# Gelu, gates and diagonals by four picks, two tables fetched in turns of four rows, the selection in four parts

### Which function is being tuned?

```python
def chunk(hc):                                    # 128 tokens
    q = (hc @ w_query).reshape(PEER_CHUNK, PEER_HEADS, 2, D_KEY // 2)
    s = jnp.einsum('chpd,hpnd->chpn', q, sub_keys)
    s_top, i_top = lax.top_k(s, PEER_TOPK)        # 16 of 128 keys, in each of two halves
    cand = s_top[:, :, 0, :, None] + s_top[:, :, 1, None, :]
    ...
    best, pos = lax.top_k(cand, PEER_TOPK)        # 16 of the 256 pairs
    eid = jnp.take_along_axis(cand_id, pos, axis=-1)
    gate = jax.nn.softmax(best, axis=-1)
    u = jnp.take(u_tab, eid, axis=0)              # a row of 1024 for each token, head and pick
    act = jax.nn.gelu(jnp.einsum('chkd,cd->chk', u, hc)) * gate
    v = jnp.take(v_tab, eid, axis=0)
    return jnp.einsum('chk,chkd->cd', act, v)
```

### What does the change do?

The work on a head's sixteen picks is cut into four groups (`QUAD` = 4). VectorE makes four dots and the gates of these four, four times over. ScalarE makes the gelu of four, waits for their gates and writes their four diagonals; its exponentials for the selection stand behind the third group. The steps of the selection are those of before in the same order but for one cast (`sidf`), which moves up; they are cut into four parts, each with a short head between the dots and the gates of a group and the rest behind these gates. GpSimd issues the gathers in turns: four rows of u, four of v. The slots stay eight and eight. A diagonal may be written again as soon as the matmuls of the same pick of the head before are done, where before all sixteen of that head had to be; the semaphores `u_free` and `v_free` become `dot_done` and `uv_free`. In the first head of a layer, four u and eight v are issued ahead of the end of the queries as before, then four u, and then the turns; the second head's gathers come behind all of the first's.

The selection's functions are only cut in two each (`halves_top` and `halves_rest`, `second_top` and `second_rest`, `pairs_top` and `pairs_rest`, `keys_top` and `keys_rest`), and the diff of their bodies is left out here: a `_top` is, in this order, the two MAX8 of the scores, the two MAX8 of what is left, the MAX8 of the pairs with the cast of `sidf`, and the two bit operations on `pos` with their cast.

```diff
 ARENA = 22760
-UB, VB = 8, 8
+SLOTS, QUAD = 8, 4
+QUADS = 16 // QUAD
...
         eid_moved = sem("eid_moved")
         idx_ready = sem("idx_ready")
-        u_in = [sem(f"u_in{i}") for i in range(UB)]
-        v_in = [sem(f"v_in{i}") for i in range(VB)]
-        u_free = sem("u_free")
-        v_free = sem("v_free")
+        u_in = [sem(f"u_in{i}") for i in range(SLOTS)]
+        v_in = [sem(f"v_in{i}") for i in range(SLOTS)]
+        uv_free = sem("uv_free")
+        dot_done = sem("dot_done")
...
                             pe.wait_ge(diag_ready, i * 32 + (pick0 + k + 1))
-                            pe.wait_ge(v_in[k % VB], i * (32 * 16 // VB) + 16 * ((pick0 + k) // VB + 1))
+                            pe.wait_ge(v_in[k % SLOTS],
+                                       i * (32 * 16 // SLOTS) + 16 * ((pick0 + k) // SLOTS + 1))
                             for h in range(2):
                                 last = mm(wbank(g)[:, h * 512:(h + 1) * 512], dg[:, k, :],
-                                          vbuf[:, k % VB, h * 512:(h + 1) * 512], start=False, stop=False,
+                                          vbuf[:, k % SLOTS, h * 512:(h + 1) * 512], start=False, stop=False,
                                           skip_group_check=True)
-                            last.then_inc(v_free, 1)
+                            last.then_inc(uv_free, 1)
                     head_pairs(pe, t, n, weigh)
...
                             select_in(par, i, t, i + (4 * (q0 + t) + 1))
-                        act.wait_ge(u_free, i * 32 + (UB + 16 * (head + 1)))
-                        A(gel[:, par, :], dots[:, par, :], ACT.Gelu_apprx_tanh).then_inc(gelu_done, 1)
-                        act.wait_ge(act_ready, i * 2 + (head + 1))
-                        act.wait_ge(v_free, i * 32 + (VB + 16 * head))
-                        for k in range(TOPK):
-                            A(dg[:, k, :], K("ident"), ACT.Copy, scale=actv[:, par, k:k + 1])\
-                                .then_inc(diag_ready, 1)
-                        if nxt:
-                            select_gate(i, head + 2)
+                        for qd in range(QUADS):
+                            a, b = QUAD * qd, QUAD * (qd + 1)
+                            act.wait_ge(dot_done, i * 32 + (SLOTS + 16 * head + b))
+                            A(gel[:, par, a:b], dots[:, par, a:b], ACT.Gelu_apprx_tanh).then_inc(gelu_done, 1)
+                            act.wait_ge(act_ready, i * (2 * QUADS) + (QUADS * head + qd + 1))
+                            act.wait_ge(uv_free, i * 32 + (16 * head + b))
+                            for k in range(a, b):
+                                A(dg[:, k, :], K("ident"), ACT.Copy, scale=actv[:, par, k:k + 1])\
+                                    .then_inc(diag_ready, 1)
+                            if nxt and qd == 2:
+                                select_gate(i, head + 2)
                     head_pairs(act, t, n, weights)
...
         def _(pool):
-            pool.sem_inc(u_free, UB)
-            pool.sem_inc(v_free, VB)
...
                         pool.nop(nofuse=True)
-                    def fetch(i, par, bufs, tab, free, arrive, a, b):
+                    def fetch_u(i, par, a, b):
                         for k in range(a, b):
-                            pool.wait_ge(free, i * 32 + (128 * q + 16 * par + k + 1))
+                            pool.wait_ge(dot_done, i * 32 + (128 * q + 16 * par + k + 1))
                             pool.nop(nofuse=True)
                             nc.gpsimd.indirect_dma_start(
-                                bufs[k % len(bufs)], None, tab,
+                                ub[k % SLOTS], None, w["u_tab"],
                                 bass.IndirectOffsetOnAxis(ap=ixf[:, par, k:k + 1], axis=0))\
-                                .then_inc(arrive[k % len(bufs)], 16)
-                    u = ub, w["u_tab"], u_free, u_in
-                    vv_ = [vbuf[:, k, :] for k in range(VB)], w["v_tab"], v_free, v_in
+                                .then_inc(u_in[k % SLOTS], 16)
+                    def fetch_v(i, par, a, b):
+                        for k in range(a, b):
+                            pool.wait_ge(uv_free, i * 32 + (128 * q + 16 * par + k + 1 + TOPK - SLOTS))
+                            pool.nop(nofuse=True)
+                            nc.gpsimd.indirect_dma_start(
+                                vbuf[:, k % SLOTS, :], None, w["v_tab"],
+                                bass.IndirectOffsetOnAxis(ap=ixf[:, par, k:k + 1], axis=0))\
+                                .then_inc(v_in[k % SLOTS], 16)
+                    def fetch(i, par, quads):
+                        for qd in quads:
+                            fetch_u(i, par, QUAD * qd, QUAD * (qd + 1))
+                            fetch_v(i, par, QUAD * qd, QUAD * (qd + 1))
                     if t == 0:
                         numbers(0, 0)
-                        fetch(0, 0, *u, 0, 4)
-                        fetch(0, 0, *vv_, 0, VB)
+                        fetch_u(0, 0, 0, QUAD)
+                        fetch_v(0, 0, 0, SLOTS)
                         filled(pool, s.query + PH - 1)
-                        fetch(0, 0, *u, 4, TOPK)
+                        fetch_u(0, 0, QUAD, 2 * QUAD)
+                        fetch(0, 0, (2, 3))
                         numbers(0, 1)
-                        fetch(0, 1, *u, 0, UB)
-                        fetch(0, 0, *vv_, VB, TOPK)
-                        fetch(0, 1, *u, UB, TOPK)
-                        fetch(0, 1, *vv_, 0, TOPK)
+                        fetch(0, 1, range(QUADS))
                     with pool.Fori(1 if t == 0 else 0, PH // 2) as i:
                         for par in range(2):
                             numbers(i, par)
-                            fetch(i, par, *u, 0, TOPK)
-                            fetch(i, par, *vv_, 0, TOPK)
+                            fetch(i, par, range(QUADS))
         @block.vector
...
                 for par in range(2):
                     dve.wait_ge(sel_full[1], 4 * q0 + 1)
-                    select(0, 4 * q0, par, 4 * q0, TOPK * par, [first_scores(s, par, p_) for p_ in range(2)])
+                    st = Steps(0, 2 * SEL_STEPS * 4 * q0, par)
+                    sc = [first_scores(s, par, p_) for p_ in range(2)]
...
                     def weights(i, par, nxt):
                         head = 8 * q + par
-                        for k in range(TOPK):
-                            dve.wait_ge(u_in[k % UB], i * (32 * 16 // UB) + 16 * ((16 * head + k) // UB + 1))
-                            V.tensor_tensor_reduce(ub[k % UB], ub[k % UB], xn[:, t, :], 1.0, 0.0,
-                                                   ALU.mult, ALU.add, dots[:, par, k:k + 1]).then_inc(u_free, 1)
-                        dve.wait_ge(gelu_done, i * 2 + (head + 1))
-                        V.tensor_tensor(actv[:, par, :], gel[:, par, :], gate[:, bass.ds(i * 32 + par * 16, TOPK)],
-                                        ALU.mult).then_inc(act_ready, 1)
+                        it, pair = i + (4 * q + 1), 4 * q + 1
+                        st = Steps(i, 2 * SEL_STEPS * pair, par)
+                        sc = [ring[2 * par + p_][:, 0:NK] for p_ in range(2)]
+                        at = 2 * TOPK + TOPK * par
+                        def quad_dots(qd):
+                            for k in range(QUAD * qd, QUAD * (qd + 1)):
+                                dve.wait_ge(u_in[k % SLOTS],
+                                            i * (32 * 16 // SLOTS) + 16 * ((16 * head + k) // SLOTS + 1))
+                                u = ub[k % SLOTS]
+                                V.tensor_tensor_reduce(u, u, xn[:, t, :], 1.0, 0.0, ALU.mult, ALU.add,
+                                                       dots[:, par, k:k + 1]).then_inc(dot_done, 1)
+                        def quad_gates(qd):
+                            a, b = QUAD * qd, QUAD * (qd + 1)
+                            dve.wait_ge(gelu_done, i * (2 * QUADS) + (QUADS * head + qd + 1))
+                            V.tensor_tensor(actv[:, par, a:b], gel[:, par, a:b],
+                                            gate[:, bass.ds(i * 32 + (par * 16 + a), QUAD)],
+                                            ALU.mult).then_inc(act_ready, 1)
+                        quad_dots(0)
                         if nxt:
-                            select(i, 4 * q + 1, par, i + (4 * q + 1), 2 * TOPK + TOPK * par,
-                                   [ring[2 * par + p_][:, 0:NK] for p_ in range(2)])
+                            halves_top(st, par, it, sc)
+                        quad_gates(0)
+                        if nxt:
+                            halves_rest(st, par, it, sc)
+                        quad_dots(1)
+                        if nxt:
+                            second_top(st)
+                        quad_gates(1)
+                        if nxt:
+                            second_rest(st)
```

(12 more changed lines are left out.)

38 lines of the change are left out of this document (22 added, 16 removed).

### What did one profiled run look like?

How to read it: one execution, slowest core, us unless ns; L and a number is a source line. 1 busy time by engine, 2 the same in 40 slices (tenths; PEclk the granted TensorE clock), 3 DMA queues, 4 the chain that set the end, 5 groups by cost and what they waited for, 6 DMA issues and landing times. The chain is left out here.

```text
span 4160.9 us, 34138 instructions
## 1 busy us (share of the span) xinstructions
PE 3060.9 (74%) x9132; PEld 1699.2 (41%) x9132; DVE 2165.5 (52%) x4984; ACT 716.4 (17%) x1779; POOL 1672.1 (40%) x1616
## 2 busy tenths in 40 slices
PE   7699986666556666566667895655665689997998
PEld 5354442222222222222224664222222266765676
DVE  6888535555656555665546415565655432223223
ACT  1230011111112111112112211111211021014101
POOL 0200005677767667777660004777766600000000
PEclk9899998888878888887888997877888899998899
DMA  5136519999999999999991146999999823432243
GB/s 226 62 108 226 191 38 343 345 342 341 348 346 350 341 346 350 354 351 346 348 348 55 41 157 254 334 351 335 356 349 348 328 116 149 154 142 96 91 152 116
DMA packets 243614, 1037.47 MB, mean 249 GB/s; under 512 B 27056, under 2 KB 27184, under 8 KB 225200
## 3 DMA queue, kind: packets, MB, share of 16 engines
q0 software_dynamic: 221184, 805.40, 52.8%
q1 hardware_dynamic: 22320, 230.70, 14.7%
HBM read 1034.94 MB, written 1.05 MB: 249 GB/s over the span
## 5 line engine op out<-in xcount | busy, mean ns | idle before, releaser
L1019 PE MATMUL wide<-arena 128*128 128x512 f32 x3072 | 1426.3, 628 | 883.8 <-ACT arena L1361 883.8
L1019 PEld LDWEIGHTS wide<-arena 128*128 128x128 f32 x3072 | 616.7, 203 | 1665.4 <-issue 1354.2
L1541 POOL DMA_INDIRECT arena<-in_v_tab,arena x768 | 785.9, 1023 | 434.9 <-PE wide L1019 305.3
L1966 DVE CUSTOM_DVE_ANT_0 arena<-arena,xn 128x1024 f32<-128x1024 f32 x384 | 469.5, 1225 | 738.8 <-DMA arena<-in_u_tab,arena 730.0
L1966 DVE CUSTOM_DVE_ANT_0 hT_b<-hT_b,xn 128x1024 f32<-128x1024 f32 x384 | 470.0, 1225 | 118.8 <-DMA hT_b<-in_u_tab,arena 109.3
L1541 POOL DMA_INDIRECT hT_b<-in_u_tab,arena x384 | 460.2, 1199 | 137.8 <-issue 115.3
L1541 POOL DMA_INDIRECT arena<-in_u_tab,arena x384 | 379.2, 988 | 146.3 <-issue 102.1
L1102 PE MATMUL ring<-hT_b,wbuf 128*128 128x256 f32 x1536 | 343.8, 383 | 2.4 <-ACT hT_b L1373 2.4
L1356 ACT ACTIVATE arena<-arena 128x16 f32<-128x16 f32 x48 | 10.4, 216 | 1884.6 <-DVE arena L1966 1884.6
L1102 PEld LDWEIGHTS ring<-hT_b,wbuf 128*128 128x128 f32 x1536 | 295.1, 192 | 62.1 <-issue 23.2
L1531 POOL COPY arena<-arena 128x16 uint32 (+1 forms) x48 | 10.3, 215 | 663.5 <-DVE arena L1936 663.2
(11 more groups left out here) (260 smaller groups left out, 2944.4 us busy)
## 6 DMA issues: line engine op xcount, KB each, us to landing
wbuf<-in_w_ffn SPq DMA_DIRECT2D x48, 1536.0 KB, 6.3
wbuf<-in_w_mod_rows SPq DMA_DIRECT2D x44, 1024.0 KB, 5.1
wbuf<-in_w_m SPq DMA_DIRECT2D x16, 2048.0 KB, 8.4
arena<-in_v_tab,arena POOLq DMA_INDIRECT x768, 5.8
wbuf<-in_w_out SPq DMA_DIRECT2D x4, 2048.0 KB, 8.0
wbuf<-in_w_query SPq DMA_DIRECT2D x4, 2048.0 KB, 7.4
wbuf<-in_lru_in SPq DMA_DIRECT2D x4, 2048.0 KB, 10.9
arena<-in_u_tab,arena POOLq DMA_INDIRECT x384, 6.1
```

The source lines that it names most:

```text
L1019: last = mm(wbank(g)[:, h * 512:(h + 1) * 512], dg[:, k, :], vbuf[:, k % VB, h * 512:(h + 1) * 512], start=False, stop=False, skip_group_c ...
L1541: nc.gpsimd.indirect_dma_start(bufs[k % len(bufs)], None, tab, bass.IndirectOffsetOnAxis(ap=ixf[:, par, k:k + 1], axis=0))\
L1966: V.tensor_tensor_reduce(ub[k % UB], ub[k % UB], xn[:, t, :], 1.0, 0.0, ALU.mult, ALU.add, dots[:, par, k:k + 1]).then_inc(u_free, 1)
```

### What were the times without the change?

| | |
|---|---|
| time, median of 3 runs | 4160.13 us (4156.2 to 4160.43) |
| the profiled execution: span from first to last instruction | 4160.9 us |
| mean granted TensorE clock | 0.870 |
| busy: TensorE, VectorE, ScalarE, GpSimd | 3060.9, 2165.5, 716.4, 1672.1 us |
| packets of the gathers' queue (software_dynamic) | 805.40 MB, 52.8% of 16 DMA engines' span |
| moved from HBM in all | 1034.94 MB, 249 GB/s over the span |

### Did it help?

The edit saved 4.4% of the run time.

The changed kernel takes 3976.45 us (median of 4 runs, 3971.07 to 3996.76) where the kernel before takes 4160.28 (4 runs, 4156.2 to 4168.49): a ratio of 0.956, 95% interval 0.953 to 0.959. The forecast was 4009 us in a range of 3930 to 4100. The profiled execution has a span of 3972.0 us against 4160.9, a difference of 188.9, and a mean granted clock of 0.913 against 0.870.

The account below looks back on a forecast made before the run. No engine was full; a closed chain from u through dots and TensorE's picks to the next u set the head. Gains 132.7 - 20 + 30 + 8 = 150.7 us off 4160.9 gave 4010.2 profiled, 4009 us median, range 3930 to 4100.

Parts of the forecast that it names:

- The closed chain: Old head: sixteen u issued, last dot, gates and diagonal, v at TensorE's pace, next head's u; sum 48.63 us.
- The head: Steady-state heads of the gather stages: 48.56 us falls to 45.4, range 43.5 to 47.5; 42 heads bring 132.7 us.
- GpSimd's own sum, 44.7: Per head on GpSimd: gathers 33.86 us, 32 gaps of 0.30, copy and wait for the numbers 1.12; 44.7 us.
- the 45.7 worked out for the DMA: Per head on the DMA: 16.78 MB at 367 GB/s, scaled from 349 at share 0.95 to a full one; 45.7 us.
- The waits costed at nothing: Within heads: waits of v for picks, selection steps and ScalarE's exponentials are covered; without cover 1 to 2 us a head each.
- Between tiles: At four tile ends GpSimd waits 6.7 us for the next numbers' copy; 5 us lost each, 20 together.
- First two heads: Start of each layer: first dots get their matmuls at once, v are not held; 15 us gained each, 30 together.
- Last head: End of each layer: 59.6 us from last copy to end of picks becomes 55.6; 4 us gained each, 8 together.
- A clock below 0.81 in the stage: Sign expected in the gather stage if the forecast held: TensorE's clock below 0.81.
- The first rival: TensorE's four bursts a head run mostly at its lower clock level, slower than before: 4518 us; chance 7%.
- The shared port: Gathers beside two-input VectorE dots lengthen by the number of dots, which is unchanged, so the forecast sum stays.
- the fourth rival: The DMA keeps to 399 GB/s and gathers lengthen less: 42.5 us a head, 3888 us; chance 8%.

Follow-up runs that it names:

- the first experiment: The changed kernel with all sixteen u of a head gathered ahead of all sixteen v again, groups of four kept: 4194.08 us, 1.006 of the kernel before.
- the last: The kernel before the change with the token's row for the dots in a PSUM bank and nothing else: 4137.8 us beside 4167.9.
- the fastest kernel: The changed kernel without GpSimd's tile-end wait for VectorE's copy, numbers copied one group early, token's rows for the dots in PSUM: 3818.51 us, ratio 0.916.

### Why the prediction held, and where it was off

**What bounded the kernel: right.** The closed chain was the cause. With the turns, 272.8 of the 305.3 us that GpSimd was idle ahead of v for matmuls are gone; with the old order of gathers (the first experiment) the gain is gone too; and the old kernel gains little from shorter gathers (the last).

**The head: right in kind, mis-sized.** The step that failed is "Two limits this near to each other add some to both. I take 45.4". The 38 heads within a tile take 44.37 us. GpSimd's own sum, 44.7, was near the answer; the 45.7 worked out for the DMA was no limit. That figure scaled 349 GB/s at a share of 0.95 up to a full one, but the busy share here is no measure of what the engines can move: 378 GB/s at 0.99 in the change, 401 at 1.01 and 406 at 1.02 once the gathers come faster. The one 4 us window at 399 was the better sign. The term 42 x (48.56 - 45.4) = 132.7 us comes out as 42 x (48.56 - 44.37) = 176.0: 43 us more, where the whole sum was 38 short of the measured 188.9. The other terms' misses take back the rest.

**The waits costed at nothing: right within a tile.** Only five v of the whole run wait visibly longer than 0.30 us for a matmul, 7.3 us together, all in the layers' first heads; TensorE's pauses are some 1 to 4 us, four a head; half the matmuls would gain 0.3 us a head.

**Between tiles: right.** Forecast: a wait of 6.7 us, of which 5 are lost. Shown: 6.75 us, and the four heads take 49.73, 51.53, 50.70 and 48.98, 5.9 more than the others; 23.5 us in all against 20. (The terms of the place where the copy comes, 6.1, 1.3, 1 and 4.5, add up to 12.9 and not to 13.3; that would make the wait 6.3.)

**First two heads: too high.** 8.8 us in layer 0 (113.2 to 104.4 from the first head's copy to the third's) and 13.6 in layer 1 (106.5 to 92.9): 22.3 against 30. The prediction's own working, 88.3 less 71 less 2 to 8, gives 9 to 15 a layer; it took the upper end where the middle, 12 a layer and 24 together, was near.

**Last head: too low.** 5.4 us and 6.1 us, 11.5 against 8.

**Sum.** 42 heads 152.8, first heads 22.3, last heads 11.5: 186.6 of the span's 188.9. The forecast sum was 150.7: 43 us too little for the heads, 8 too much for the first heads, 3.5 off at the tile ends one way and at the last heads the other.

**The clock: wrong in the signs to look for.** "A clock below 0.81 in the stage" didn't come: it is 0.86 from 1200 to 1300 us, where the earlier trace rows has 0.81. The pauses are short, and each burst gets back to the upper level, if it left it, within itself: 7.13 us against 10.11. The first rival did not occur. The Trainium skill, TensorE: Matmul & The Clock Gate, section "Why this matters for your kernels", warns of pauses between bursts once they are long enough; the trace has pauses of 3.15 and 3.66 us with slower bursts behind them and of 1.32 and 0.95 us with bursts at the upper level, so it agrees in direction, but before there had been one pause of 18 us a head, and against that four short ones are the better case.

**The shared port: the sum held by luck.** "The lengthening goes by the number of dots" gave the right sum, 33.5 against 33.86 us. But with the same 768 dots the gathers take 32.7 us a head in groups of eight, 35.7 with all u first and 36.3 with half rows. The traces show what counts in place of the number: where in a dot a gather starts. Two dots and two gathers of the change:

```profile
1279.56 1.23 DVE L1998 CUSTOM_DVE_ANT_0 hT_b<-hT_b,xn 128x1024 f32<-128x1024 f32 x1 [4.07 <-DMA hT_b<-in_u_tab,arena]
1279.82 1.78 POOL L1555 DMA_INDIRECT arena<-in_v_tab,arena  x1 [0.30 <-issue]
...
1280.83 1.23 DVE L1998 CUSTOM_DVE_ANT_0 hT_b<-hT_b,xn 128x1024 f32<-128x1024 f32 x1
1281.90 0.97 POOL L1555 DMA_INDIRECT arena<-in_v_tab,arena  x1 [0.30 <-issue]
```

Each gather ends 0.81 us after the end of the dot in which it started (1280.79 and 1281.60, 1282.06 and 1282.87), and the long one of the earlier trace rows 0.80 us (1228.20 and 1229.00). Of the 536 gathers of the change that start while a dot has 0.15 us or more to run, 99% end 0.76 to 0.87 us after it; in the kernel before, in groups of eight, with half rows and with all u first it is 96 to 99%. So a gather that starts with a dot takes 1.98 us and one that starts 0.15 us before a dot's end 0.96, and a dot that begins while a gather runs does not lengthen it (168 of the change's start outside any dot and see one begin, mean 0.942). In a run of dots 1.27 us apart each next gather starts near the end of a dot, as the second one above, and loses almost nothing; in groups of eight 526 dots start 1.2 to 1.3 us behind the one before. With all u first 378 start 1.15 us behind the one before, and 120 gathers that start with or shortly behind the start of such a dot take 1.9 us or more.

The chance that the fourth rival got (8%, "the DMA has more in it") mixed two things: the DMA did have more in it, yet the lengthening stayed, as the DMA had no part in it.

**What stays open.** No run moved the start of the gathers against the dots and left the rest alone, so the reading above stands on five kernels' traces and on the two in which the second input is gone. Nor did a run show what the DMA can move beyond 406 GB/s, as GpSimd's pace ended there.

### What carries over to other kernels?

When a kernel prefetches through one in-order queue, write out how far the queue runs ahead of each consumer: here sixteen gathers of one table held back sixteen of the other, and the turns, with the same instructions, took the time from 1.006 to 0.956 of the kernel before. After such a change ask anew what the freed engine's own instructions cost: some 3 us a head of GpSimd's time were lengthening by VectorE's second SBUF input, and taking it away was worth 0.7% while the chain was the bound and 3.7% once it was not. And take a resource for the bound by removing some of its load, not by a busy share of 0.95.

### What did the runs show of the hardware?

- An indirect gather of 128 rows of 4 KB takes GpSimd 0.94 us and 0.30 to the next; with rows of 2 KB, outside the dots, 0.95. One that starts while a VectorE dot with two SBUF inputs runs ends 0.81 us after that dot's end, and so takes up to 1.98 us; with one of the two in PSUM, or with one input, the means stay at 0.94 to 0.97.
- A VectorE dot over 1024 columns takes 1.22 us with its second input in PSUM, 1.23 with it in SBUF.
- The busy share of the DMA engines is 0.98 at 373 GB/s and 1.02 at 406 GB/s with rows of the same size.
- GpSimd waits 0.90 us for its own copy of 16 numbers before it issues the gather that reads them; issued eight gathers ahead, the copy costs 0.37 us in all (1239.71 to 1240.08 in the fastest kernel).
